# Latent attention: query latents projected before their norm, the norm's factor applied to the queries

## The diff under test

ScalarE and VectorE split the three query tiles right out of PSUM, with the gain g_q but without the norm's factor. The first query projections (slabs 3 and 4) take these; the sums per token run inside the first of them, the spread inside the second. The factor, with the attention's scale, is copied to `rstd`, and VectorE multiplies the queries by it as it reads them from PSUM (the rotary part into `rope_raw`, the rest into `tmp`), in both halves of the heads; ScalarE then makes the high part from `tmp`. The two key/value tiles are normalised as before, after the spread. Slab 2 and the query projections use other PSUM banks, the key's rotary part comes before the norm, and the casts of slabs 4 and 5 have moved.

```diff
 
 SUM_READY = {"mla_q": 1, "mla_kv": 2, "ln": 2, "conv": 19, "ffn": 20, "ple": 21}
 SQUARED = {"mix": 28, "conv": 32, "dil": 33, "ffn": 42, "ple": 46}
-RSTD = {"mix": 1, "conv": 2, "attn": 3, "ffn": 4, "ple": 5}
+RSTD = {"mla": 1, "mix": 2, "conv": 3, "attn": 4, "ffn": 5, "ple": 6}
 
 
 
...
 HALF = T // 2
 
 PIECES = ((0, 1), (1, 2), (2, 4), (4, 6), (6, 8))
+
+
+MLA_Q_BANKS = (((0, 6), (4, 7)), ((0, 2), (4, 6)))
+SWAP_BANK = (2, 6, 7, 3, 7)
 
 
 
...
         tok_sums, var_ready, std_ready = sem("tok_sums"), sem("var_ready"), sem("std_ready")
         tok_ready, spread_done, rstd_ready = sem("tok_ready"), sem("spread_done"), sem("rstd_ready")
         norm_z, norm_hi = sem("norm_z"), sem("norm_hi")
+        q_full = sem("q_full")
         c_read, c_full, c_split, c_ready = sem("c_read"), sem("c_full"), sem("c_split"), sem("c_ready")
         rope_in, rope_swapped, rope_out, rope_hi, rope_lo = (
             sem("rope_in"), sem("rope_swapped"), sem("rope_out"), sem("rope_hi"), sem("rope_lo"))
...
             return (0, 1, 2, 7, 3, 4, 5, 6)[t]
 
         def out_banks(g):
-            return 4 if g - 2 in AFTER_NORM else banks(g)
+            return 4 if g - 2 in AFTER_NORM or g == MLA_IN + 2 else banks(g)
 
         block = ctx.enter_context(nc.Block())
 
...
             act.wait_ge(eps_set, 2)
             for j in range(3):
                 g = MLA_IN + j
-                b = banks(g)
+                b = out_banks(g)
                 act.wait_ge(slab_done, g + 1)
                 if j < 2:
-                    nc.scalar.activation(c_raw[:, 2 * j:2 * j + 2, :], ps[:, b:b + 2, :], ACT.Copy)
+
+                    for t in range(2 * j, 2 + j):
+                        nc.scalar.activation(c_hi[:, t, :], ps[:, b + t - 2 * j, :], ACT.Copy, scale=col("g_q", t))
+                    if j:
+                        nc.scalar.activation(c_raw[:, 3, :], ps[:, b + 1, :], ACT.Copy)
                     nc.scalar.activation(tmp[:, j, :, :], ps[:, b:b + 2, :], ACT.Square).then_inc(c_read, 1)
                 else:
                     act.wait_ge(c_split, 1)
...
                     nc.scalar.activation(tmp[:, 0, 0, :], ps[:, b, :], ACT.Square).then_inc(c_read, 1)
                 cast(g + 2)
             root("mla", 8)
-            for t in range(5):
-                act.wait_ge(c_full, t + 1)
-                nc.scalar.activation(c_hi[:, t, :], c_raw[:, t, :], ACT.Copy).then_inc(c_split, 1)
             act.wait_ge(rope_out, 1)
             nc.scalar.activation(kr_hi[:, :], rope_cos[:, :], ACT.Copy).then_inc(rope_hi, 1)
+            cast(MLA_HALF + 2)
+            act.wait_ge(spread_done, NORM["mla"])
+            nc.scalar.activation(rstd[:, :], ps[:, 2, :], ACT.Copy, scale=MLA_SCALE).then_inc(rstd_ready, 1)
+            for t in range(3, 5):
+                act.wait_ge(c_full, t - 2)
+                nc.scalar.activation(c_hi[:, t, :], c_raw[:, t, :], ACT.Copy).then_inc(c_split, 1)
 
 
             for half in range(2):
                 g = MLA_HALF + 4 * half
                 for p in range(2):
-                    b = 4 * p
-                    act.wait_ge(slab_done, g + p + 1)
                     n = 1 + 2 * half + p
-                    act.wait_ge(rope_out, n)
-                    nc.scalar.activation(rope_raw[:, :], ps[:, b + 2, :], ACT.Copy, scale=MLA_SCALE)\
-                        .then_inc(rope_in, 1)
-                    nc.scalar.activation(act_hi[:, 4 + 2 * p:6 + 2 * p, :], ps[:, b:b + 2, :], ACT.Copy,
-                                         scale=MLA_SCALE).then_inc(proj_hi, 1)
-                    cast(g + p + 2)
+                    act.wait_ge(q_full, n)
+                    nc.scalar.activation(act_hi[:, 4 + 2 * p:6 + 2 * p, :], tmp[:, p, :, :], ACT.Copy)\
+                        .then_inc(proj_hi, 1)
+                    if half or p:
+                        cast(g + p + 2)
                     act.wait_ge(rope_out, n + 1)
                     nc.scalar.activation(qr_hi[:, p, :], rope_cos[:, :], ACT.Copy).then_inc(rope_hi, 1)
                 for p, dst in ((2, kn_hi), (3, mv_hi)):
-                    b = 4 * (p - 2)
                     act.wait_ge(slab_done, g + p + 1)
                     for q in range(2):
-                        nc.scalar.activation(dst[:, 2 * q:2 * q + 2, :], ps[:, b + 2 * q:b + 2 * q + 2, :],
-                                             ACT.Copy).then_inc(proj_hi, 1)
+                        b = 4 * (p - 2) + 2 * q
+                        nc.scalar.activation(dst[:, 2 * q:2 * q + 2, :], ps[:, b:b + 2, :], ACT.Copy)\
+                            .then_inc(proj_hi, 1)
                     if p == 2:
                         cast(g + 4)
                         load_table(ACT.Exp)
...
             def rope_rotate(n):
 
                 dve.wait_ge(rope_in, n + 1)
-                if n:
-                    dve.wait_ge(rope_lo, n)
                 nc.vector.tensor_tensor(rope_cos[:, :], rope_raw[:, :], cossin[:, 0, :], ALU.mult)
                 dve.wait_ge(rope_swapped, n + 1)
-                bank = (6, 3, 7, 3, 7)[n]
+                bank = SWAP_BANK[n]
                 link(nc.vector.tensor_tensor(rope_sin[:, :], ps[:, bank, :], cossin[:, 1, :], ALU.mult))
                 nc.vector.tensor_tensor(rope_cos[:, :], rope_cos[:, :], rope_sin[:, :], ALU.add)\
                     .then_inc(rope_out, 1)
 
 
             dve.wait_ge(line_done, 1)
+            def latent_lo(t, bank):
+                split_scaled(c_lo[:, t, :], ps[:, bank, :], col("g_q", t), c_hi[:, t, :]).then_inc(c_ready, 1)
+
             dve.wait_ge(c_read, 1)
+            latent_lo(0, 0)
+            latent_lo(1, 1)
             link(nc.vector.tensor_tensor(sum1[:, :], tmp[:, 0, 0, :], tmp[:, 0, 1, :], ALU.add))
             nc.vector.tensor_copy(mark[:, :], sum1[:, 0:1]).then_inc(c_split, 1)
             nc.vector.tensor_copy(negmax[:, 1:2], sum1[:, 0:1]).then_inc(slab_read, 1)
             cast(2)
             dve.wait_ge(slab_read, 1)
             dve.wait_ge(c_read, 2)
+            latent_lo(2, 2)
             nc.vector.tensor_tensor(sum1[:, :], sum1[:, :], tmp[:, 1, 0, :], ALU.add).then_inc(sum_ready, 1)
             nc.vector.tensor_copy(sum2[:, :], tmp[:, 1, 1, :]).then_inc(slab_read, 1)
             cast(3)
...
             dve.wait_ge(c_read, 3)
             nc.vector.tensor_tensor(sum2[:, :], sum2[:, :], tmp[:, 0, 0, :], ALU.add).then_inc(sum_ready, 1)
             nc.vector.tensor_copy(negmax[:, 0:1], tmp[:, 0, 0, 0:1]).then_inc(slab_read, 1)
+            cast(4)
+            rope_rotate(0)
             dve.wait_ge(tok_sums, NORM["mla"])
             for at, scale in ((0, D / Q_RANK), (4, D / KV_RANK)):
-                ins = nc.vector.tensor_scalar(tok_v[:, at:at + 4], ps[:, 4, at:at + 4], float(scale), RMS_EPS,
+                ins = nc.vector.tensor_scalar(tok_v[:, at:at + 4], ps[:, 3, at:at + 4], float(scale), RMS_EPS,
                                               ALU.mult, ALU.add)
             ins.then_inc(var_ready, 1)
             invert_root("mla", 8)
-            dve.wait_ge(spread_done, NORM["mla"])
-            for t in range(5):
-                bank, gain = (4, col("g_q", t)) if t < 3 else (5, col("g_kv", t - 3))
-                nc.vector.scalar_tensor_tensor(c_raw[:, t, :], c_raw[:, t, :], gain, ps[:, bank, :],
-                                               ALU.mult, ALU.mult).then_inc(c_full, 1)
-                if t:
-                    dve.wait_ge(c_split, 1 + t)
-                    split(c_lo[:, t - 1, :], c_raw[:, t - 1, :], c_hi[:, t - 1, :]).then_inc(c_ready, 1)
-            dve.wait_ge(c_split, 6)
-            split(c_lo[:, 4, :], c_raw[:, 4, :], c_hi[:, 4, :]).then_inc(c_ready, 1)
-            cast(4)
-            rope_rotate(0)
             dve.wait_ge(rope_hi, 1)
             split(kr_lo[:, :], rope_cos[:, :], kr_hi[:, :]).then_inc(rope_lo, 1)
+            cast(MLA_HALF + 2)
+            dve.wait_ge(spread_done, NORM["mla"])
+            for t in range(3, 5):
+                nc.vector.scalar_tensor_tensor(c_raw[:, t, :], c_raw[:, t, :], col("g_kv", t - 3), ps[:, 3, :],
+                                               ALU.mult, ALU.mult).then_inc(c_full, 1)
+            for t in range(3, 5):
+                dve.wait_ge(c_split, t - 1)
+                split(c_lo[:, t, :], c_raw[:, t, :], c_hi[:, t, :]).then_inc(c_ready, 1)
 
 
             for half in range(2):
                 g = MLA_HALF + 4 * half
                 for p in range(2):
-                    n = 6 * half + p
-                    dve.wait_ge(proj_hi, n + 1)
-                    split_scaled(act_lo[:, 4 + 2 * p:6 + 2 * p, :], ps[:, 4 * p:4 * p + 2, :], MLA_SCALE,
-                                 act_hi[:, 4 + 2 * p:6 + 2 * p, :]).then_inc(slab_read, 1)
-                    cast(g + p + 2)
-                    rope_rotate(1 + 2 * half + p)
-                    dve.wait_ge(rope_hi, 2 + 2 * half + p)
+                    n = 1 + 2 * half + p
+                    b, b_rope = MLA_Q_BANKS[half][p]
```

(79 more changed lines are left out.)

## What the kernel has to compute

```python
def _rmsnorm(x, g):
    xf = x.astype(jnp.float32)
    return (xf * lax.rsqrt(jnp.mean(xf * xf, -1, keepdims=True) + RMS_EPS) * g).astype(x.dtype)

def _mla(x, w_in, g_q, g_kv, w_uq, w_uk, w_uv, w_o, pos):
    h = x @ w_in                                        # 384 + 256 + 64 columns
    c_q = _rmsnorm(h[..., :MLA_Q_RANK], g_q)            # query latents, three tiles of 128
    c_kv = _rmsnorm(h[..., MLA_Q_RANK:MLA_Q_RANK + MLA_KV_RANK], g_kv)   # two tiles
    k_r = _rope(h[..., MLA_Q_RANK + MLA_KV_RANK:], pos)
    q = jnp.einsum('bsr,rhd->bshd', c_q, w_uq)
    q_n = q[..., :MLA_NOPE_DIM]
    q_r = _rope(q[..., MLA_NOPE_DIM:], pos)
    ...
```

## Where the time went without the edit

| | before |
|---|---|
| median of 3 runs | 1813.9 us (1813.67 to 1814.55) |
| profiled execution, its own time | 1814.21 us |
| its span in the profile | 1812.4 us |
| TensorE matmuls busy | 1773.6 us (98%) |
| VectorE busy | 983.6 us (54%) |
| ScalarE busy | 668.3 us (37%) |
| mean granted TensorE clock | 0.992 |

### One profiled run, no edit

How to read it: one execution, slowest core, us unless ns; L and a number is a source line. 1 busy time by engine, 2 the same in 40 slices (tenths; PEclk the granted TensorE clock), 3 DMA queues, 4 the chain that set the end, 5 groups by cost and what they waited for, 6 DMA issues and landing times.

```text
span 1812.4 us, 23486 instructions
## 1 busy us (share of the span) xinstructions
PE 1773.6 (98%) x9636; PEld 1510.2 (83%) x9636; DVE 983.6 (54%) x1433; ACT 668.3 (37%) x938; POOL 1.9 (0%) x11
## 2 busy tenths in 40 slices
PE   9999999999999999999999999999998999999998
PEld 7777998888889988998888889888787788888886
DVE  3666663334347666753434347657566665356554
ACT  3445442313134576441313233434354232222332
POOL 0000000000000000000000000000000000000000
PEclk9899999999999999999999999999999999999999
DMA  8211232222322221223222223112111223322341
GB/s 283 93 52 42 94 117 93 93 96 90 116 85 101 72 71 66 76 81 105 93 93 94 91 97 113 55 62 93 47 71 58 94 103 122 122 93 93 116 151 59
DMA packets 28597, 169.74 MB, mean 94 GB/s; under 512 B 2848, under 2 KB 7392, under 8 KB 9440
## 3 DMA queue, kind: packets, MB, share of 16 engines
q1 hardware_dynamic: 22592, 156.44, 24.2%
q10 hardware_dynamic: 5920, 12.08, 2.0%
HBM read 166.39 MB, written 5.27 MB: 95 GB/s over the span
## 4 chain that ended last, share of the span: by engine, by line
PE 89%; DVE 5%; ACT 4%; issue 1%; DMA 1%; DVEq 0%; SPq 0%; ACTq 0%
PE ps L1664 29%; PE ps L1666 27%; PE ps L1665 27%; DVE w_lo L888 2%; PE ps L1797 2%; ACT w_hi L419 1%; DMA stage<-slabs 1%; PE ps L1776 1%; PE ps L2010 0%; ACT y L576 0%; PE ps L2142 0%; PE ps L1737 0%; ACT act_hi L581 0%; PE ps L1917 0%; PE ps L1728 0%
## 5 line engine op out<-in xcount | busy, mean ns | idle before, releaser
L1664 PE MATMUL ps<-act_hi,w_lo 128*128 128x512 f32 (+1 forms) x1504 | 545.9, 363 | 14.6 <-issue 4.4
L1666 PE MATMUL ps<-act_lo,w_hi 128*128 128x512 f32 (+1 forms) x1504 | 538.7, 358 | 0.0
L1665 PE MATMUL ps<-act_hi,w_hi 128*128 128x512 f32 (+1 forms) x1504 | 538.7, 358 | 0.0
L419 ACT ACTIVATE w_hi<-stage 128x2048 fp32r<-128x2048 f32 (+4 forms) x147 | 267.5, 1820 | 378.4 <-PE ps L1666 377.2
L888 DVE TENSOR_TENSOR w_lo<-stage,w_hi 128x2048 fp32r<-128x2048 f32 (+6 forms) x152 | 322.5, 2123 | 85.8 <-ACT w_hi L419 78.9
L1664 PEld LDWEIGHTS ps<-act_hi,w_lo 128*128 128x128 f32 x1504 | 284.4, 189 | 62.5 <-issue 13.8
L1666 PEld LDWEIGHTS ps<-act_lo,w_hi 128*128 128x128 f32 x1504 | 284.3, 189 | 42.3
L1665 PEld LDWEIGHTS ps<-act_hi,w_hi 128*128 128x128 f32 x1504 | 284.4, 189 | 40.1
L1664 PE MATMUL ps<-hid_hi,w_lo 128*128 128x512 f32 (+1 forms) x608 | 218.4, 359 | 2.1 <-DVE w_lo L888 2.1
L1666 PE MATMUL ps<-hid_lo,w_hi 128*128 128x512 f32 (+1 forms) x608 | 216.9, 357 | 0.0
L1665 PE MATMUL ps<-hid_hi,w_hi 128*128 128x512 f32 (+1 forms) x608 | 215.3, 354 | 0.0
(11 more groups left out here) (293 smaller groups left out, 2172.2 us busy)
## 6 DMA issues: line engine op xcount, KB each, us to landing
stage<-slabs SPq DMA_DIRECT2D x147, 1024.0 KB, 4.8
bias_rows<-bias_line ACTq DMA_DIRECT2D x1, 3072.0 KB, 15.2
strips<-dilated ACTq DMA_DIRECT2D x2, 1024.0 KB, 4.8
out<-y ACTq DMA_DIRECT2D x4, 512.0 KB, 2.6
y<-x_t ACTq DMA_DIRECT2D x3, 512.0 KB, 8.8
strips<-bias_rows ACTq DMA_DIRECT2D x1, 1024.0 KB, 5.6
strips<-bias_rows ACTq DMA_DIRECT2D x2, 512.0 KB, 4.2
stage<-slabs SPq DMA_DIRECT2D x3, 256.0 KB, 8.6
```

The costliest lines, as they stand in the source:

```text
L419: nc.scalar.activation(w_hi[p][:, 0:w], stage[s][:, 0:w], ACT.Copy).then_inc(cast_hi, 1)
L1664: mm(out, l_lo, r_hi, start=start, stop=False, skip_group_check=shared)
L1665: mm(out, l_hi, r_hi, start=False, stop=False, skip_group_check=shared)
L1666: return mm(out, l_hi, r_lo, start=False, stop=stop, skip_group_check=shared)
```

## On the chip

Change in run time: +0.51%.

| | before | after |
|---|---|---|
| median | 1813.41 us (1811.37 to 1814.81, 10 runs) | 1820.72 us (1818.97 to 1828.00, 10 runs) |
| ratio after / before | | 1.0051, 95% interval 1.0042 to 1.0061 |
| profiled execution, its own time | 1814.21 us | 1827.11 us |
| its span | 1812.4 us | 1825.3 us |
| TensorE busy | 1773.6 us | 1776.4 us |

The kernel is slower by 0.51%, some 9 us by the ratio, which is that of the means (1813.2 and 1822.5 us); the medians differ by 7.3. The profiled execution of the changed kernel is the second longest of ten, 6.4 us above the median, so its losses are larger than those of a usual run. Its span is 12.9 us longer than that of before. Of these, 1.1 come before ScalarE's copy of the key's rotary part, 5.5 from there to the first half's values, 4.5 in the second half, and 1.8 behind it, in code that the change did not touch.

What follows compares the result with a forecast made beforehand. TensorE was taken to bound the kernel (98% busy), but not where the change acts; +0.5 for VectorE's chain, +1.9 for the clock and about 2.0 in the second half sum to +4.4, giving 1818.3 us, range 1811.5 to 1821.5.

Steps and rivals of the forecast that it cites:

- the clock's term: First half, value projection: idle as long took the clock down before; four microseconds at 0.43 a matmul cost +1.9 us.
- The spread would end near 57.5 us: First half, norm: the spread, inside the second query projection, ends near 57.5 us, where it was 54.0.
- VectorE's chain behind it would cost 0.5 us net: First half: the second rotary ends near 77.9 us and TensorE idles some 5.5 before the value projection: +0.5 us.
- the long hole: First half, ahead of the value projection: TensorE stands idle for some 5.5 us.
- VectorE gains 3.6 us of multiplies: Second half, query reads: VectorE gains 2 x 1.8 us, of which about 2.0 exceed the slack.
- that slack: Second half: the slack behind the key projection, which VectorE's added multiplies exceed by about 2.0 us.
- The prediction's other outcome: Clock holds through the hole and VectorE's second-half additions hide behind TensorE: unchanged near 1814.3 us.

Runs made afterwards that it cites:

- both edits: The changed kernel with TensorE kept busy in the first half of the heads and ScalarE reading the second half's queries: 1814.85 us, ratio 1.0008.

## Afterwards

### Why the prediction had the direction and not the size

The direction was right and so was the mechanism: the norm is not removed but moved, and VectorE's chain from the spread through the queries to the second rotary leaves TensorE idle. The size was not, above all that of the clock's term: 4.4 us were forecast, and about 9 came by the ratio 1.0051 (1.0042 to 1.0061), 7.3 by the medians.

**The main cause of the slowdown is that the change opens holes in TensorE's work ahead of the key and value projections, of 3.0 and 5.4 us in the first half of the heads and 2.1 in the second, and that the clock falls behind them (behind that of the second half in two of the four traces that have it).** With TensorE kept busy in the first half's holes and the second half's queries read by ScalarE as before, the kernel took 1814.85 us against 1813.97, a ratio of 1.0008 (0.9998 to 1.0018). Below, "with the clock held" means: with matmuls that nobody reads filling the first half's holes.

1. *The spread would end near 57.5 us and VectorE's chain behind it would cost 0.5 us net.* Nearly right. Relative to the end of slab 2 the spread ended 12.7 us later (forecast 12.9), and with the clock held the second rotary ended 33.8 us later (forecast 33.3). The first half then took 39.78 us against 38.80 and 38.13 in the two traces of the kernel before's order: 1.0 to 1.7 us more, not 0.5.

2. *"Idle as long took the clock down before": +1.9 us in the value projection.* This is the term that was mis-sized; it measured 4.6. It was applied to the long hole alone. The shorter one, 3.0 us ahead of the key projection, took the clock down too (0.79 over that projection). The first rotary swap waits for half of that projection (12 of its 24 matmuls; the prediction said two thirds), and VectorE waited 5.16 us for it, 3.37 with the clock held: the first rotary came 1.8 us late, relative to the same start, and with it all that follows. So a slow matmul was paid for in the chain that made the next hole. The value projection itself took 8.75 us for 5.96, 2.8 more. Together 4.6, the difference of 44.33 and 39.78 us for the stage. That shorter holes can do this stood in the trace of before: around the norm TensorE waited no longer than 1.7 and 2.3 us, with the small matmuls of the sums and the spread between these waits, and the clock was low behind both (waits: in total, times, longest; windows: stretch, length, busy time and count of PE, PEld, DVE, ACT and POOL, granted clock, DMA share, GB/s):

```profile
PE ps L1728 <- DVE sum L1185: 1.7, 1, 1.7
PE ps L1664 <- DVE c_lo L888: 2.3, 1, 2.3
48.00:52.00 4.00, 4.00 (x14) 2.92 (x15) 0.93 (x6) 0.79 (x2) 0.00 (x0) 0.50 0.00 0
56.00:60.00 4.00, 3.69 (x10) 2.94 (x11) 3.95 (x7) 1.98 (x4) 0.00 (x0) 0.62 0.00 0
```

In whole runs, with ScalarE reading the second half's queries, the kernel had ratios of 1.0033 (1.0022 to 1.0044) without the matmuls that hold this clock and 1.0008 (0.9998 to 1.0018) with them.

The Trainium skill, "TensorE: Matmul & The Clock Gate", section "HAM oscillation — how this bites in real kernels", describes the same pattern: a TensorE that waits between bursts begins the next burst slow. The traces agree, with granted clocks of 0.79 and 0.65 in the two projections behind the holes, and 1.00 in both when the holes are filled; but only the value projection was slow from its start, the key projection's first matmuls still took 0.23 us, and 0.43 from 1.7 us on.

3. *In the second half, VectorE gains 3.6 us of multiplies, of which 2.0 exceed the slack.* Too little, and the rows named for that slack end before the second half: it took 22.0 us instead of 19.06 with the clock up, +2.9, and 23.6, +4.5, where the clock fell in its hole of 2.1 us, which the sum did not allow for. These multiplies alone, put into the kernel before, cost a ratio of 1.0022 (1.0010 to 1.0034), about 4 us on average; five of ten executions took 1813.71 to 1815.30 us and five 1819.09 to 1820.46. So this part can arise without the norm being late.

4. *Left out: the start.* The split of the query latents stands ahead of slab 2's cast. TensorE waited 2.0 to 2.5 us for slab 2 in all six traces of the changed order, and 0 and 0.6 in two of the order before; the stage took 13.2 to 13.6 us with the clock up and 14.8 to 15.3 with it down, against 10.9 and 11.7. The 0 and the 10.9 are of the trace of before, where the clock was at 0.87 from 12 to 25 us: slab 1 ended later there, and the cast was in time. From the first read of slab 0's result to the end of the cast the changed order takes 6.8 us, 0.7 more. Ahead of that read stands a small transfer, which landed at 26.3 to 27.0 us in the changed kernels and at 25.0 and 25.8 in the others; why is open. Casting slab 2 ahead of the split left the wait at 2.0 us, with another releaser, and the kernel took 1822.51 us, so this part has no price of its own in whole runs.

One point stays open. Each of the two remedies by itself did little to the median: with the first half's clock held 1820.65 us, with the second half read by ScalarE 1820.05, against 1820.72, though their stages shrank by 4.6 and 4.5 us in the traces. By the ratios they took off some 2.5 and 3.3 us (1.0037 and 1.0033 after 1.0051), with intervals that overlap. Both traces show a lower clock behind other holes, ahead of slab 2 or in the second block. The unchanged code behind the second half took 1672.4 and 1671.6 us in them, and 1669.7 with both remedies, so that 2.7 and 1.9 us of what the traces differ by lie there; whether that is what hides the gain, and whether the remedies bring it about, was not tried. What the two are worth together is shown; what each is worth alone is not.

The prediction's other outcome, 1814.3 us if the clock holds and the second half hides its multiplies, did not come: neither condition held. With the clock held and those multiplies taken out, the kernel took 1814.85 us.

### What to carry to other kernels

A step that is moved off the critical path is worth nothing if the chain behind it still ends the same wait; add up the engine's work from where it starts to that wait. When TensorE gets a new hole, charge the clock for each hole, also the short ones, and ask whether the slow matmuls feed the chain that opens the next one. A multiply that moves to the engine whose chain the next stage waits for costs what it adds to that chain once the slack is spent: here 2.9 us for the two query reads of the second half, with the clock up.

### What was unexpected of the hardware

The clock does not fall after every hole of the same length. Unchanged code of the second block has a hole of 1.82 us in each of two traces; the stretch behind it, in the kernel before and in the one with both edits (windows, columns as above):

```profile
1157.40:1165.00 7.60, 7.40 (x33) 6.13 (x34) 7.35 (x10) 0.00 (x0) 0.00 (x0) 1.00 0.00 0
```

```profile
1160.80:1168.40 7.60, 7.40 (x25) 5.90 (x26) 7.35 (x10) 0.00 (x0) 0.00 (x0) 0.78 0.00 0
```

33 matmuls fit in one and 25 in the other. In front of slab 2 the holes of 2.0 to 2.5 us were followed by a lower clock in four of six traces, and the second half's hole of 2.1 us in two of the four traces that have it unfilled. So single executions can differ by microseconds (the unchanged code behind the second half took from 1669.4 to 1672.8 us in the eight traces), and one trace can tell more of a loss, or less, than the median holds.
